# A mask added by matmul becomes a GpSimd select, and two input tiles get buffers of their own

**Profile.** One profiled execution on the slowest core, in us unless ns is written; L12 is line 12 of the kernel. 1 busy time (PEld: TensorE's weight loads), 2 busy tenths in 40 slices (PEclk: granted clock), 3 DMA queues, 4 the chain that ended last, 5 costly groups with the idle time before them and its releaser, 6 DMA issues.

```text
span 2692.9 us, 46952 instructions; the slowest of 8 cores (2671.4 to 2692.9 us)
## 1 busy us (share of the span) xinstructions
PE 2385.8 (89%) x17266; PEld 1241.3 (46%) x17266; DVE 1421.0 (53%) x3261; ACT 1416.4 (53%) x3020; POOL 533.8 (20%) x1419
## 2 busy tenths in 40 slices
PE   4768878988999989998999889999899988998698
PEld 2343434444544444444555445444455444554343
DVE  5646644576465664645556644556534564223433
ACT  2433634256615773367735678357784377665311
POOL 3232422052102220031102320022100041002100
PEclk9889889989999999999999999999999999999889
DMA  9967589964352545434353533534344342333334
GB/s 167 242 147 217 138 154 177 264 195 117 110 189 95 183 107 163 133 121 144 119 169 110 183 92 115 179 101 161 105 102 149 106 149 82 106 111 120 116 118 133
DMA packets 183381, 382.79 MB, mean 142 GB/s; under 512 B 88432, under 2 KB 95600, under 8 KB 183152
## 3 DMA queue, kind: packets, MB, share of 16 engines
q1 hardware_dynamic: 155472, 286.86, 34.3%
q0 software_dynamic: 12560, 37.87, 9.2%
q10 hardware_dynamic: 15120, 55.06, 6.4%
HBM read 346.94 MB, written 48.76 MB: 147 GB/s over the span
## 4 chain that ended last, share of the span: by engine, by line
PE 69%; DVE 14%; DMA 5%; ACT 5%; issue 4%; POOL 3%; SPq 0%; DVEq 0%; ACTq 0%; POOLq 0%
PE psb L151 42%; PE pss L151 16%; PE pso L151 10%; ACT P L159 3%; DVE TH L127 2%; DMA UT<-UA 2%; DVE OXA L123 2%; ACT junk L159 1%; DVE RT L119 1%; DVE H L119 1%; DMA UTBF<-OXA 1%; DVE UTBF L119 1%; PE psb L155 1%; POOL RS L119 1%; POOL SUMS L119 1%
## 5 line engine op out<-in xcount | busy, mean ns | idle before, releaser
L159 ACT ACTIVATE P<-pss 128x512 bf16<-128x512 f32 (+1 forms) x1728 | 874.1, 529 | 453.7 <-PE pss L151 421.7
L151 PE MATMUL psb<-UTBF,WB 128*128 128x512 bf16 (+1 forms) x3456 | 887.4, 380 | 27.4 <-DVE UTBF L119 20.9
L151 PE MATMUL pss<-QS,KE 128*128 128x512 bf16 (+3 forms) x1152 | 425.8, 373 | 51.7 <-ACT P L159 47.6
L151 PEld LDWEIGHTS psb<-UTBF,WB 128*128 128x128 bf16 x3456 | 321.0, 100 | 305.1 <-issue 18.8
L135 POOL TENSOR_SCALAR_AFFINE_SELECT P<-P 128x128 bf16<-128x128 bf16 x736 | 231.6, 322 | 833.4 <-ACT P L159 820.2
L151 PEld LDWEIGHTS pso<-VV,P 128*128 128x128 bf16 x4224 | 277.2, 100 | 232.4 <-POOL P L135 17.3
L151 PE MATMUL psb<-WB,AT 128*128 128x512 bf16 x1400 | 374.3, 383 | 8.0 <-DVE UTBF L115 5.9
L151 PE MATMUL pso<-VV,P 128*128 128x65 bf16 x4224 | 319.7, 196 | 20.8 <-POOL P L135 14.0
L127 DVE SCALAR_TENSOR_TENSOR TH<-TH,psb 128x512 f32<-128x512 f32 x176 | 120.6, 685 | 269.1 <-ACT TH L159 268.6
L159 ACT ACTIVATE TH<-psb 128x512 f32<-128x512 f32 x176 | 104.9, 596 | 202.3 <-PE psb L151 201.3
L127 DVE SCALAR_TENSOR_TENSOR AT<-psb,TH 128x512 bf16<-128x512 f32 x176 | 121.4, 690 | 120.9 <-PE psb L151 118.6
(11 more groups left out here) (235 smaller groups left out, 2870.8 us busy)
## 6 DMA issues: line engine op xcount, KB each, us to landing
WB<-keep_b SPq DMA_DIRECT2D x321, 512.0 KB, 3.7
WA<-keep_a ACTq DMA_DIRECT2D x105, 512.0 KB, 4.9
WB<-wb POOLq DMA_DIRECT2D x46, 512.0 KB, 8.8
keep_b<-WB SPq DMA_DIRECT2D x46, 512.0 KB, 10.2
H<-x SPq DMA_DIRECT2D x32, 512.0 KB, 6.5
XT<-x SPq DMA_DIRECT2D x28, 512.0 KB, 4.7
out<-FO SPq DMA_DIRECT2D x28, 512.0 KB, 5.0
gpost<-gpost SPq DMA_DIRECT2D x24, 512.0 KB, 5.9
```

The lines of the kernel that those rows point to most:

```text
L151: return self.carry(self.eng.matmul(*a, **k))
L159: return self.carry(self.eng.activation(**k))
```

**Starting point.**

| | before |
|---|---|
| time, median of 3 runs | 2692.74 us (2689.92 to 2693.53) |
| profiled execution, its own time | 2693.92 us |
| its span on the slowest core (core 1) | 2692.9 us |
| TensorE busy | 2385.8 us (89%) |
| VectorE busy | 1421.0 us (53%) |
| ScalarE busy | 1416.4 us (53%) |
| GpSimd busy | 533.8 us (20%) |
| share of the chain that ended last: TensorE | 69% |
| the same: VectorE, DMA, ScalarE, GpSimd | 14%, 5%, 5%, 3% |
| mean granted TensorE clock, core 1 | 0.955 |

**Computes.**

```python
cmp_end_np = np.arange(n_cmp) * CMP_STRIDE + CMP_BLOCK - 1
...
s_c = jnp.einsum("bqgrd,bkgd->bgrqk", qb, k_cmp) * scale
p_c = masked_softmax(s_c, cmp_end[None, :] <= t[:, None])
o_c = jnp.einsum("bgrqk,bkgd->bqgrd", p_c, v_cmp)
imp = jnp.einsum("bgrqk,ks->bgqs", p_c, slc_map)
...
o = gb[..., 0:1] * o_c + gb[..., 1:2] * o_s + gb[..., 2:3] * o_w
```

**Modification.**

- The compressed branch has one matmul for each score tile. On the tile with the edge GpSimd sets P to zero where the block isn't visible, a select on 128x512; the value matmul waits for it. The tables `tri` and `cmpb` and their loads are gone.
- Of chunk 1, the third and fourth x tiles (numbers 6 and 7) go to WX0 and WX1, weight buffers that are free by then, and are loaded at the beginning of chunk 0's selected branch.
- The angles of chunk 1 are computed at 0.7 of chunk 0's selected branch instead of at its beginning.
- The far part of the block table (`ewide`, columns 512 and on) is loaded by GpSimd at a projection of chunk 1 instead of at the beginning of chunk 0's selected branch.

```diff
 def edge(br, c, j):
-    return br == "win" or (br == "slc" and j >= 4 * c)
+    return br == "win" or j == c // 4 if br != "slc" else j >= 4 * c
...
-        ahead.append((0.0, (0.0, ("angles", c + 1))))
+        if c > 0:
+            ahead.append((0.0, (0.0, ("angles", c + 1))))
...
+    if c == 0:
+        ahead.append((0.7, (0.0, ("angles", 1))))
+        ahead.sort(key=lambda e: e[0])
...
+        XFAR = [W["WX%d" % i].bitcast(F32) for i in range(2)]
...
+        def x_home(c, tt):
+            return XFAR[tt - 2] if c == 1 and tt > 1 else XT[tt % 2][:, :]
...
             if br == "cmp":
-                down = 32 * (c - 4 * j)
-                masks = [(shift[:, 96 - down:224 - down], cmpb[:, :], slice(0, CH))] if c - 4 * j <= 3 else []
                 lhsT, rhs = KCMP[g][:, j * 128:(j + 1) * 128], QS[:, h, qs]
...
-            ins = pe.matmul(ps[:, qs], lhsT, rhs, start=True, stop=not masks)
-            for rows, m, cs in masks:
-                ins = pe.matmul(ps[:, cs], rows, m, start=False, stop=True)
-            ins.then_inc(*ev.up("pe_score", "s", br, c, h, j))
+            pe.matmul(ps[:, qs], lhsT, rhs, start=True, stop=True).then_inc(*ev.up("pe_score", "s", br, c, h, j))
...
             pool.wait_ge(*ev.at("e", br, c, h, j))
-            if d >= 0:
+            if br == "cmp":
+                pool.affine_select(out=pt[:, :], in_=pt[:, :], pattern=[[1, CH]], compare_op=ALU.is_ge, fill=0.0, base=512 * (c - 4 * j) - 15, channel_multiplier=-16).then_inc(
+                    *ev.up("pool_mask", "masked", br, c, h, j))
+            elif d >= 0:
...
-                if n == calm:
+                if stage == "proj" and a == [1, "qa1"]:
                     borrowed(pool, "KE0", "KE1")
                     for dst in (KE[0][64:128, CH:S], KE[1][0:64, CH:S]):
                         pool.dma_start(out=dst, in_=ewide_d[:, CH:S]).then_inc(*ev.up("cast_far", "cast_far", by=16))
...
         def sp_x(n):
             c, tt = n // 4, n % 4
-            if n >= 6:
-                sp.wait_ge(*ev.at("unit", "a", (n - 2) // 4, (n - 2) % 4))
+            if n >= 8:
+                sp.wait_ge(*ev.at("unit", "a", (n - 2) // 4 if n > 9 else 1, (n - 2) % 4 if n > 9 else n - 8))
             else:
-                borrowed(sp, "XT%d" % (n % 2))
-            sp.dma_start(out=XT[n % 2][:, :], in_=x_d[n * 128:(n + 1) * 128, :]).then_inc(*ev.up("x_tile%d" % (n % 2), "x", c, tt, by=16))
+                borrowed(sp, "XT%d" % (n % 2) if n < 6 else "WX%d" % (n % 2))
+            sp.dma_start(out=x_home(c, tt), in_=x_d[n * 128:(n + 1) * 128, :]).then_inc(
+                *ev.up("x_tile%d" % (n % 2) if n not in (6, 7) else "x_far%d" % (n % 2), "x", c, tt, by=16))
...
                     sp.wait_ge(*ev.at("mixed", a[1], 3))
                     sp.wait_ge(*ev.at("mm", "ysum", a[1]))
                     sp_pos(a[1] + 1)
+                    if a[1] == 0:
+                        sp_x(6)
+                        sp_x(7)
```

More of the change, by code:

```diff
@@ L585, in lay_out @@
     gpost_d = din("gpost", [3, D])
-    shift_d = din("shift", [128, 352]); ewide_d = din("ewide", [64, S]); tri_d = din("tri", [128, 256])
-    cmpb_d = din("cmpb", [128, CH]); pat_d = din("pat", [128, 256]); vinit_d = din("vinit", [128, 512])
+    shift_d = din("shift", [128, 352]); ewide_d = din("ewide", [64, S]);
+    pat_d = din("pat", [128, 256]); vinit_d = din("vinit", [128, 512])
     cols_d = din("cols", [128, 4])
@@ L636, in lay_out @@
         shift = sb("shift_s", [128, 352], BF16); ident, halves = shift[:, 96:224], shift[:, 224:352]; mean = sb("mean", [128, 1], BF16)
-        tri = sb("tri_s", [128, 256], BF16); cmpb = sb("cmpb_s", [128, CH], BF16)
         pat = sb("pat_s", [128, 256], F32)
@@ L870, in pe_score @@
             if br == "cmp":
-                down = 32 * (c - 4 * j)
-                masks = [(shift[:, 96 - down:224 - down], cmpb[:, :], slice(0, CH))] if c - 4 * j <= 3 else []
                 lhsT, rhs = KCMP[g][:, j * 128:(j + 1) * 128], QS[:, h, qs]
-            else:
[L875 to L879, removed]
-            ins = pe.matmul(ps[:, qs], lhsT, rhs, start=True, stop=not masks)
-            for rows, m, cs in masks:
-                ins = pe.matmul(ps[:, cs], rows, m, start=False, stop=True)
-            ins.then_inc(*ev.up("pe_score", "s", br, c, h, j))
+            elif br == "slc":
+                lhsT, rhs = KE[g][:, j * 128:(j + 1) * 128], QS[:, h, qs]
+            else:
+                lhsT, rhs = KW[g][:, (j % 8) * 128:(j % 8 + 1) * 128], QS[:, h, qs]
+            pe.matmul(ps[:, qs], lhsT, rhs, start=True, stop=True).then_inc(*ev.up("pe_score", "s", br, c, h, j))
         def pe_value(br, c, tile):
@@ L1095, in act_unit @@
                 act.wait_ge(*ev.at("x", c, tt))
-                src, n = XT[tt % 2][:, :], D
+                src, n = x_home(c, tt), D
             elif kind == "m":
@@ L1380, in pool_first @@
                     pool_load(use)
-                for dst, src in ((W2K[:], krows(w2k_d)), (W2V[:], krows(w2v_d)), (tri[:], tri_d), (cmpb[:], cmpb_d),
+                for dst, src in ((W2K[:], krows(w2k_d)), (W2V[:], krows(w2v_d)),
                                  (VCMP[:].rearrange("p j g e -> p (j g e)"), vinit_d)):
@@ L1527, in sync_program @@
                     sp_turn(*a)
-                if stage == "unit" and a[0] == "a" and a[1] > 0 and 4 * a[1] + a[2] + 2 < NT:
+                if stage == "unit" and a[0] == "a" and a[1] > 0 and 8 <= 4 * a[1] + a[2] + 2 < NT:
                     sp_x(4 * a[1] + a[2] + 2)
@@ L1563, in dve_unit @@
             n = 512 if kind == "ya" else D
-            src = dict(a=XT[tt % 2][:, :] if c else H[:, tt, :], m=MM[:, tt % 2, :], ya=YATT[:, tt, :]).get(kind, H[:, tt, :])
+            src = dict(a=x_home(c, tt) if c else H[:, tt, :], m=MM[:, tt % 2, :], ya=YATT[:, tt, :]).get(kind, H[:, tt, :])
             if before:
@@ L1962, in _consts @@
     ewide = (np.arange(S)[None, :] // 64 == np.arange(64)[:, None]).astype(np.float32)
-    kk = p[:, None]; tt = np.arange(128)[None, :]
-    tri = np.concatenate([np.where(kk > tt, -NEG, 0.0), np.where(kk <= tt, -NEG, 0.0)], axis=1).astype(np.float32)
-    cmpb = np.where(np.arange(CH)[None, :] < 16 * kk + 15, -NEG, 0.0).astype(np.float32)
     pat = np.zeros((128, 256), np.float32)
@@ L1982, in _consts @@
     cols[:, 2] = EPS
-    return dict(shift=shift, ewide=ewide, tri=tri, cmpb=cmpb, pat=pat, vinit=vinit, cols=cols)
+    return dict(shift=shift, ewide=ewide, pat=pat, vinit=vinit, cols=cols)
 def _prep_shared(S, inp):
```

**Outcome.** New time over old: 0.9958, so close to no change.

| | before | after |
|---|---|---|
| time, median over 21 runs each | 2695.44 us | 2685.15 us |
| ratio of the runs, 95% interval | | 0.9958 (0.9941 to 0.9976) |
| profiled execution, its own time | 2693.92 us | 2690.21 us |
| span of the slowest core | 2692.9 us (core 1) | 2689.1 us (core 3) |
| TensorE busy | 2385.8 us (core 1) | 2385.4 us (core 3); 2358.6 us (core 1) |

The kernel is faster by 0.42%, which is 11.3 us of 2693 (6.5 to 15.9 by the interval). The medians of the table hold a few runs in which a die ran at a lower clock; the ratio leaves them out. The spans of single cores can't be compared with each other across the two executions: core 1 is 25 us shorter, core 3 is 13 us longer, as each core's clock falls at other moments.

A forecast was written before the change was run, and what follows sets the result against it. The prediction took TensorE to bound the kernel: 2692.7 - 12.3 (mask matmuls) + 2 (select) - 9 (idle in chunk 0's selected branch) = 2673 us, 8 times in 10 between 2661 and 2686.

The forecast's parts named there:

- 56 x 0.22 = 12.3 us on the path: Compressed branch, chunks 1 to 7: 56 mask matmuls of 0.22 us each leave TensorE's path, saving 12.3 us.
- I charge 2 us in all: GpSimd select on 128x512, at most 1.2 us, between exponential and value matmul: costs 2 us in all, mostly in chunk 0.
- Of 13 us idle some 9 are saved: Selected branch of chunk 0: chunk 1's x tiles there in time save some 9 of TensorE's 13 us idle.
- The strongest case for slower: GpSimd select takes 2.5 us, holds back values and norm operations: 48 us lost against 21 won, 2720 us; slower 0.04.

**Why the prediction was right in direction and about double in size.**

The prediction was 20 us faster, 2673 us. Measured were 11.3 us faster (6.5 to 15.9) and a median of 2685.15 us, which is just inside the stated range of 2661 to 2686. The cause of the gain was read rightly: mask matmuls that cost TensorE 0.22 us each, and x tiles that came too late. Both terms of the sum were too large, and a loss of 3 us was not in it.

**"56 x 0.22 = 12.3 us on the path."** The prediction took every mask matmul of chunks 1 to 7 as saved time. The 0.22 us are right (0.216, so 12.1 us for 56), that all 56 count is not. One place late in the run without gaps stood for all. With the mask moved to GpSimd and nothing else changed, the compressed branches of chunks 1 to 7 gave 6.5 us. The rest went as follows.
- 2.8 us: two of the eight masks in a chunk (one in chunk 4) lay ahead of a wait of TensorE that grew by as much without them, as in chunk 3 a wait for ScalarE from 1.4 to 1.8 us.
- 1.1 us: in chunks 3 and 6 TensorE caught up with VectorE's gated products (0.86 and 0.22 us, the same with no mask and no select at all).
- 1.7 us: there VectorE was also held by the wide selects. Its sum of two SBUF tiles took 0.72 and 0.84 us beside one, 0.42 without. With a select of 128 columns the two chunks gained 0.98 and 0.74 us.

12.1 - 2.8 - 1.1 - 1.7 = 6.5.

**"I charge 2 us in all" for the select, mostly in chunk 0.** The select took 0.61 us, not up to 1.2. Without any mask, chunk 0's compressed branch was 0.5 us shorter; there the values did wait for the select (1.7 us on core 1, in part in place of a wait for VectorE). The charge is of the right size (0.5 + 1.7 us), but most of it came in chunks 3 and 6 and by VectorE, not in chunk 0. That the sum of the two fits is luck.

**"Of 13 us idle some 9 are saved."** TensorE's largest wait for the x tiles' units fell from 14.5 to 5.4 us on core 1, as forecast, though how 9 of the 13 us were arrived at was not worked out, and on four other cores it fell by 6.6 to 8.4 us. The step that failed is that the angles (the rope angles of chunk 1, computed on VectorE) were taken to be free once they stood behind the x work. They hold VectorE for 7.6 us (158.6 to 166.2), the sums of the selected branch queue up behind them, and TensorE waits 4.9 us for a bank. With the moves alone and the mask matmuls kept, the gain up to chunk 1's compressed branch was 4.1 us in the median of four cores (1.7 to 8.4). With the angles put behind the attention norm the 4.9 us went, but a wait of 2.7 us came at the start of chunk 1.

**What was not in the sum.** All four kernels with the select and no added waits (the changed kernel, the select alone, the angles put later, the narrower select) lost about 3 us late in chunk 7, 100 us behind the last select of a compressed branch. TensorE's program is shorter by the mask matmuls and has other waits, so a 16 KB fetch of it fell among the DMA transposes of the cross attention (2.3 to 3.0 us after the first one on all cores of the changed kernel). The transpose landed after 4.74 us instead of 3.25, TensorE waited 2.2 us instead of 0.7, and its granted clock in the ten microseconds around the wait was 0.83. With 48 empty waits at the start of TensorE's program the fetch moved, the transpose landed after 3.28 us, the wait was 0.7 us again and the clock 1.00.

The strongest case for slower, a select of 2.5 us that holds everything back, did not occur at 0.61 us. (Its price of 1.5 us more for each select does not follow from 2.5 us and the 1.2 us of the sum, which would give 1.3.)

The main cause of the measured 11.3 us is thus two gains of similar size: 8 us (1 to 16) with the select alone, 8 us (1 to 15) with the moves alone, by timing. By the starts of the matmuls they are 6.5 us (mask matmuls gone from TensorE) and 4.1 us (x tiles earlier, less what the angles take back), less 3 us for the fetch. Summed over all stretches, the medians of the traces give about 7 us for the whole, and the median span of the eight cores fell by 9.4 us; both lie inside the interval around 11.3, and with single cores moved by up to 25 us through their clocks it can't be settled further. Nor is it shown how the gain of the moves is shared between the two buffers, the later angles and the later table load, which were not moved one by one.

**What to carry to other kernels.**

Work taken off the busiest engine pays only where that engine has no wait shortly behind it: count the removed instructions that stand ahead of a wait as nothing, and look for the engine that is caught up with. A block of work on an in-order engine that is moved out of one critical stretch must be priced at its new place too; a split into pieces between the heads would be the next thing to try and was not tried here. A change of a program's length moves its instruction fetches against the rest, so a loss far from the change, equal on all cores, is worth a look at the instruction queue's packets.

**What the runs showed of the hardware that was not expected.**

- A GpSimd select on SBUF and a VectorE operation with two SBUF inputs hold each other up in either direction: 0.84 us instead of 0.42 for the VectorE sum that starts 0.05 us after a select, 0.48 instead of 0.29 us for the select that starts 0.09 us after a sum. A sum with one input in PSUM kept its 0.42 us beside a select.
- A select on 128x512 bf16 takes 612 ns, one on 128x128 325 ns: four times the columns for less than twice the time.
- One 16 KB packet of instructions among DMA transposes went with 1.5 us more to the first one's landing. That the packet slows the transposes is shown by moving it: where it came 4.8 us or more after the first was issued, the third or the fourth transpose was the slow one. By which part of the DMA hardware is not shown.
- A wait that is 1.5 us longer cost 3 us, as TensorE's granted clock in the ten microseconds around it was 0.83 instead of 1.00, so it ran part of them at 1.2 GHz.
